# Gathering expert rows by an indirect transfer instead of by one-hot products, in a two-layer mLSTM/gMLP trunk with eight experts

## The chip, the cores and the metric

The kernel runs on one core of a Trainium2 chip. The metric is device time in microseconds (us) of one execution. Before the change the median of 3 runs is 1413.86 us (1410.31 to 1414.2). All rows shown come from one profiled execution of 1411.31 us.

## The reference, cut to what matters

Two layers over 256 tokens of 1024 channels, in float32. Each layer has a mixer, then a channel mixer. In the first layer the channel mixer is a dense SwiGLU, in the second one a SwiGLU over 8 experts of which each token takes 2. The change touches only the second one and the router ahead of it:

```python
logits = t @ w_router                       # t: 256 x 1024, normalised rows
top_v, top_i = lax.top_k(logits, 2)
gate = softmax(top_v)
combine = sum(one_hot(top_i, 8) * gate[..., None], axis=1)
for e in range(8):
    out = out + combine[:, e:e+1] * swiglu(t, w1[e], w3[e], w2[e])   # 1024 -> 3584 -> 1024
```

## The kernel before, in words

`SEQ` is 256 tokens, kept as `NT` = 2 tiles of 128 partitions. Each float32 product of the heavy kind is done as three fp32r products of split operands: ScalarE copies a tile to a high part (`high13`, `high2`), VectorE subtracts to get a low part (`low13`, `low2`), and TensorE does high·high, high·low and low·high.

**Weights.** SyncE loads w1/w3 tiles of 1 MB (1024 KB, `load_expert`, L446) into a ring `w13` of 4; GpSimd loads w2 tiles of 512 KB (`load_w2`, L551) into a ring `w2` of 4. A slot is released when VectorE has made the low part of its tile. An expert has `N13` = 28 tiles of w1/w3 and `N2` = 28 of w2.

**One step per expert.** A step j handles up to `PASS` = 128 rows of one expert. For c from 0 to 27 TensorE does `up(j, c)` (12 matmuls of 512 columns, L1750) and, `LAG` = 5 items behind, `down(j, c-5)` (6 matmuls, L1771). Each four items end in `turn` (4 transposes of the SwiGLU product, L1758). `product`, `turned_low` and `turned_high` are the VectorE and ScalarE parts of it. The first five `up` of step j+1 are interleaved with the last five `down` of step j: this is the boundary between two steps. The loop runs steps 0 to 6, and step 7 follows with `last=True`; a second pass over the experts runs only if some expert has over 128 rows.

**Which rows an expert gets.** The router gives each picked token a slot number in its expert. VectorE turns this into a one-hot matrix of 128 tokens x 128 slots for each token tile (`make_onehot`, L1241). At the boundary TensorE's `gather(j+1)` (L1711) multiplies the normalised rows `xs` by it: 16 float32 matmuls of 128x128x128, each two records in the trace, straight into a transposed result in PSUM. ScalarE (`gathered_high`, L826) and VectorE (`gathered`, L1278) split this into the operands `xsel_h` and `xsel_l` of `up(j+1, ...)`. The one-hot matrix is also transposed (L1790, at item 17) and used by `scatter` (L1725), which adds the expert's output back to the tokens in the next step, at items 6 and 9.

**Order around the change.** Every engine's order is written out by hand, and waits are on semaphores. At the boundary TensorE runs: `down(j, 22)`, `gather(j+1)`, `up(j+1, 0)`, `down(j, 23)`, `turn(j, 6)`, `up(j+1, 1)`, `down(j, 24)`, and so on. VectorE runs: `gathered(j+1)`, `product(j, 6)`, `low13` of tile 1 of step j+1 (L930), `low2`, `turned_low`. ScalarE runs the two `gathered_high`, then `high13` of tile 2 (L602).

**Router.** After the second mixer TensorE transposes the second half of x (`transpose_x(3, 1)`, L1405), does 16 records of router products in two halves (L1687), sums (L1691), 2 filler products (`warm(2)`, L1395), waits for the top-2 pick, computes slot ranks and totals (L1697 to L1701), and does `gather(0)`. ScalarE then copies it, fills `onehotT` and `y_h` with zeros and goes on to step 0.

Of the kernel before, what the change touches and what calls it, by code (L numbers as in the profile page):

```python
# [20 lines left out]
fp32 = mybir.dt.float32  # L21
# [7 lines left out]
P = 128  # L29
# [45 lines left out]
def trunk(nc, x, mix_norm_g, w_in, conv_w, conv_b, w_q, w_k, w_v, w_if, b_if, skip_m,  # L75
# [4 lines left out]
    with ctx:  # L80
# [6 lines left out]

        w13 = [sb(f"w13_{i}", [P, KH, 2, UF]) for i in range(R13)]
# [14 lines left out]
        hT_l = sb("hT_l", [P, KD, SEQ], fp32r)  # L103
        yT_h, yT_l = hT_h, hT_l
        xsel_h, xsel_l = hT_h[:, :, 0:PASS], hT_l[:, :, 0:PASS]
        wqkv = sb("wqkv", [P, 3, H, DH])
        wif = sb("wif", [P, 3 * H, 2 * H])
        GI, CT = 32, 32
        bif = sb("bif", [H, L, 2])
        wspT = sb("wspT", [P, H, P])  # L110
        gvb = sb("gvb", [P, MW])
        wr = sb("wr", [P, KD, E])
        prm = sb("prm", [P, P])
        gate_sum = sb("gate_sum", [P, GI + H])
        logit_sum = sb("logit_sum", [P, E])
        prmT = sb("prmT", [P, NROWS])
        ident = sb("ident", [P, P])
        sel = sb("sel", [H, H, P])
        before = sb("before", [P, P])
        ones_pp = sb("ones_pp", [P, P])  # L120
        neg_half = sb("neg_half", [P, NT * H])
        slot_no = sb("slot_no", [P, PASS])
        expert_no = sb("expert_no", [P, NT, E])

        ss = sb("ss", [P, NT])
        var = sb("var", [P, NT])
        rstd = sb("rstd", [P, NT])


        ARENA = 8896  # L130
# [52 lines left out]
        gT_h = sb("gT_h", [P, 2, SEQ], fp32r)  # L183
        gT_l = sb("gT_l", [P, 2, SEQ], fp32r)
# [3 lines left out]
        onehotT = sb("onehotT", [P, NT, P], fp32r)  # L188
# [4 lines left out]
        logit_part = arena[:, V_AT + KD * CT:V_AT + KD * CT + SEQ]  # L193
        spare = sb("spare", [1, 1])
# [9 lines left out]
        top_i = sb("top_i", [P, NT, 8], u32)  # L204
# [116 lines left out]
        oh_r = sem("onehot_ready")  # L321
        gx_ps = sem("gathered_in_psum")
# [147 lines left out]
        def _(pool):  # L470
            links = [0]

            def link(ins):
# [17 lines left out]
                           channel_multiplier=0, allow_small_or_imprecise_dtypes=True)  # L491
            nc.gpsimd.iota(expert_no[:], pattern=[[0, NT], [1, E]], base=0,
# [77 lines left out]
            for i in range(R2, N2):  # L570
                load_w2(0, 0, i)
            with pool.Fori(1, E) as e:
                for i in range(N2):
                    load_w2(e, e, i)
            pool.wait_ge(route_r, 1)
            last_step = pool.value_load(last_ij[0:1, 0:1], min_val=E - 1, max_val=NJ - 1)
            with pool.If(last_step >= E):
                with pool.Fori(0, E) as e:
                    for i in range(N2):
                        load_w2(e + E, e, i)  # L580
# [323 lines left out]
        def _(dve):  # L904
# [414 lines left out]
            def step(j, last):  # L1319
# [16 lines left out]
                if not last:  # L1336
                    gathered(j + 1)
# [495 lines left out]
```

## Time and profile before

| | |
|---|---|
| median of 3 runs | 1413.86 us (1410.31 to 1414.2) |
| profiled execution, its own time | 1411.31 us |
| span of that execution | 1409.4 us |
| mean granted TensorE clock | 0.988 of full |
| TensorE busy | 1378.2 us, 98% |
| VectorE busy | 1122.4 us, 80% |
| ScalarE busy | 908.2 us, 64% |
| GpSimd busy | 178.9 us, 13% |
| DMA | 417.83 MB, mean 296 GB/s |

Busy time is a union over an engine's instructions; matmuls are pipelined, so a TensorE that is 98% busy need not be at its peak. The span goes from the first to the last instruction. The own time of the execution holds 1.9 us more than the span, around it.

### The profile page before, as it was taken

To read this page: it belongs to the slowest core of one execution; us is meant where nothing else is said; L and a number is where in the kernel's file an instruction comes from. 1 tells how busy PE (TensorE), PEld (TensorE's weight loads), DVE (VectorE), ACT (ScalarE), POOL (GpSimd) and SP (SyncE) were. 2 spreads that over 40 slices of the span, in tenths; PEclk is the share of its full clock that TensorE was granted. 3 is DMA by queue.
4 is the path that set the end of the run, shared out by engine and by line. 5 is a ranking of instruction groups with operands and counts; after the bars stand their busy time and mean duration, and the time that the engine had idled before them with its cause. 6 is when DMAs were issued, how large, how long until landed. Compare 5 with 4: busy or idle time off the path is not lost.

```text
span 1409.4 us, 19049 instructions
## 1 busy us (share of the span) xinstructions
PE 1378.2 (98%) x6434; PEld 1137.1 (81%) x6434; DVE 1122.4 (80%) x1069; ACT 908.2 (64%) x867; POOL 178.9 (13%) x302
## 2 busy tenths in 40 slices
PE   8999999999989999999999999999999999999995
PEld 6878888878778888888888888888888888888883
DVE  6786555556788889888988988898898889889885
ACT  5755444447476767776676777677677766767772
POOL 1311000003211111111111111111111111111110
PEclk9999999999999999999999999999999999999997
DMA  9357556533559999999999999899899989989992
GB/s 303 111 165 269 179 180 206 200 119 110 166 175 359 373 334 365 362 371 337 352 369 336 370 359 368 325 364 374 328 371 363 368 327 357 378 325 373 359 336 75
DMA packets 199582, 417.83 MB, mean 296 GB/s; under 512 B 13132, under 2 KB 39860, under 8 KB 199540
## 3 DMA queue, kind: packets, MB, share of 16 engines
q1 hardware_dynamic: 163844, 287.99, 58.3%
q0 software_dynamic: 35504, 129.25, 24.1%
q8 instruction: 24, 0.39, 0.1%
q14 instruction: 18, 0.15, 0.0%
q10 hardware_dynamic: 192, 0.05, 0.0%
HBM read 416.21 MB, written 1.05 MB: 296 GB/s over the span
## 4 chain that ended last, share of the span: by engine, by line
PE 94%; DVE 2%; issue 2%; POOL 1%; ACT 1%; POOLq 0%; DVEq 0%; ACTq 0%
PE pb L1750 43%; PE pb L1771 21%; PE pb L1389 21%; PE pb L1711 2%; PE pb L1758 2%; PE pb L1725 1%; PE pb L1481 1%; DVE s13l L930 1%; PE pb L1405 1%; POOL arena L531 1%; PE pb L1615 0%; DVE arena L1113 0%; PE pb L1525 0%; PE pb L1395 0%; PE pb L1513 0%
## 5 line engine op out<-in xcount | busy, mean ns | idle before, releaser
L930 DVE TENSOR_TENSOR s13l<-w,s13h 128x2048 fp32r<-128x2048 f32 x269 | 614.6, 2285 | 22.0 <-ACT s13h L602 15.6
L602 ACT ACTIVATE s13h<-w 128x2048 fp32r<-128x2048 f32 x269 | 513.1, 1913 | 37.0 <-DMA w<-in_moe_w 36.0
L1750 PE MATMUL pb<-s13h,hT_h 128*128 128x512 f32 x896 | 355.2, 396 | 0.1
L1750 PE MATMUL pb<-s13h,hT_l 128*128 128x512 f32 x896 | 349.4, 390 | 0.0
L1750 PE MATMUL pb<-s13l,hT_h 128*128 128x512 f32 x896 | 349.0, 389 | 0.0
L936 DVE TENSOR_TENSOR s2l<-w,s2h 128x1024 fp32r<-128x1024 f32 x246 | 299.9, 1219 | 14.2 <-PE pb L1389 12.6
L609 ACT ACTIVATE s2h<-w 128x1024 fp32r<-128x1024 f32 x246 | 257.1, 1051 | 6.3 <-DMA w<-in_moe_w 6.3
L551 POOL DMA_DIRECT2D w<-in_moe_w x224 | 118.4, 529 | 901.6 <-DVE s2l L936 888.7
L1750 PEld LDWEIGHTS pb<-s13h,hT_l 128*128 128x128 f32 x896 | 168.1, 188 | 36.3
L1750 PEld LDWEIGHTS pb<-s13h,hT_h 128*128 128x128 f32 x896 | 168.4, 188 | 34.4 <-DVE s13l L930 0.7
L1750 PEld LDWEIGHTS pb<-s13l,hT_h 128*128 128x128 f32 x896 | 168.5, 188 | 33.5
L853 ACT ACTIVATE gT_h<-pb 128x512 fp32r<-128x512 f32 x56 | 33.5, 599 | 184.8 <-PE pb L1758 184.8
L1389 PE MATMUL pb<-s13h,hT_h 128*128 128x512 f32 (+1 forms) x368 | 147.4, 400 | 4.8 <-DVE s13l L972 2.0
L1389 PE MATMUL pb<-s13h,hT_l 128*128 128x512 f32 (+1 forms) x368 | 143.9, 391 | 0.0
L1389 PE MATMUL pb<-s13l,hT_h 128*128 128x512 f32 (+1 forms) x368 | 143.6, 390 | 0.0
L1771 PE MATMUL pb<-s2h,gT_h 128*128 128x512 f32 x448 | 139.8, 393 | 1.5 <-DVE gT_l L1310 1.5
L1771 PE MATMUL pb<-s2h,gT_l 128*128 128x512 f32 x448 | 139.7, 393 | 0.0
L1771 PE MATMUL pb<-s2l,gT_h 128*128 128x512 f32 x448 | 138.4, 390 | 0.0
L1771 PEld LDWEIGHTS pb<-s2l,gT_h 128*128 128x128 f32 x448 | 84.1, 188 | 19.3
L1771 PEld LDWEIGHTS pb<-s2h,gT_h 128*128 128x128 f32 x448 | 84.0, 188 | 19.1 <-issue 1.7
L1310 DVE TENSOR_TENSOR gT_l<-pb,gT_h 128x512 fp32r<-128x512 f32 x56 | 38.7, 690 | 76.1 <-ACT gT_h L853 76.1
L1771 PEld LDWEIGHTS pb<-s2h,gT_l 128*128 128x128 f32 x448 | 84.2, 188 | 17.8
(246 smaller groups left out, 1124.3 us busy)
## 6 DMA issues: line engine op xcount, KB each, us to landing
w<-in_moe_w SPq DMA_DIRECT2D x224, 1024.0 KB
w<-in_moe_w POOLq DMA_DIRECT2D x224, 512.0 KB, 6.6
w<-in_dense_w SPq DMA_DIRECT2D x40, 512.0 KB
w<-in_w_in SPq DMA_DIRECT2D x15, 1024.0 KB
w<-in_dense_w POOLq DMA_DIRECT2D x21, 512.0 KB, 5.6
w<-in_w_out SPq DMA_DIRECT2D x8, 1024.0 KB
w<-in_dense_w SPq DMA_DIRECT2D x4, 384.0 KB
x_sb<-in_x SPq DMA_DIRECT2D x2, 512.0 KB, 4.7
```

Source lines behind the costliest of these rows:

```text
L551: pool.dma_start(w2[n][:], moe_w2[0, bass.ds(e, 1), i * P:(i + 1) * P, :] .rearrange("a p d -> p (a d)")).then_inc(w2_rdy[n], 16)
L602: nc.scalar.activation(s13h[:, n % HI], w13_wide[n % R13], ACT.Copy).then_inc(w13_hi, 1)
L609: nc.scalar.activation(s2h[:, m % HI], w2[m % R2][:], ACT.Copy).then_inc(w2_hi, 1)
L853: nc.scalar.activation(eT_h, pb[:, 6, :].rearrange("p (b s) -> p b s", b=4), ACT.Copy).then_inc(gTh_r, 1)
L930: V.tensor_tensor(s13l[:, n % LO], w13_wide[n % R13], s13h[:, n % HI].bitcast(fp32), ALU.subtract).then_inc(w13_lo, 1)
L936: V.tensor_tensor(s2l[:, m % LO], w2[m % R2][:], s2h[:, m % HI].bitcast(fp32), ALU.subtract).then_inc(w2_lo, 1)
L1310: V.tensor_tensor(eT_l, pb[:, 6, :].rearrange("p (b s) -> p b s", b=4), eT_h.bitcast(fp32), ALU.subtract).then_inc(egT_r, 1)
L1389: ins = mm(out, x[a], w[b], start=start and i == 0, stop=stop and i == 2)
L1711: ins = mm(pb[:, 2 + i, (k % 4) * PASS:(k % 4 + 1) * PASS], xs[:, t, k * P:(k + 1) * P], onehot[:, t, :], start=t == 0, stop=t == NT - 1)
L1750: ins = mm(pb[:, q // 2, :], y[:, x, :], v[:, k, :], start=x == 0 and i == 0, stop=x == KD - 1 and i == 2)
L1758: ins = nc.tensor.transpose(pb[:, 6, i * P:(i + 1) * P], m_g[:, i * P:(i + 1) * P], ident[:])
L1771: ins = mm(pb[:, 4 + half, :], g[:, m % 4, :], w[:, half * 512:(half + 1) * 512], start=m == 0 and i == 0, stop=m == N2 - 1 and i == 2)
```

## The change

1. SBUF tensors are declared in another order, and the arena shrinks from 8896 to 8864 floats.
2. Router: the transposes of the second half of x are issued after the first half of the router products; filler products go from 2 to 2 + 4 + 2, into another PSUM bank.
3. ScalarE stores both tiles of the normalised rows `xs` to a DRAM tensor `x_rows` (2 x 512 KB), after the zero fills that follow `gather(0)`. GpSimd waits for both stores before it loads w2 tiles from the fifth on.
4. In each step but the last, TensorE multiplies the next one-hot matrix with the token numbers (4 records with one column, at item 14); VectorE copies the 128 numbers (item 15); GpSimd, after its load of w2 tile 17 (its 18th item counted from one), issues an indirect DMA that reads 128 rows of 4 KB from `x_rows` into `xg`. To allow this the one-hot transposes move from item 17 to 10, ScalarE's copy of them from 18 to 11, and `make_onehot` from 20 to 12.
5. At the boundary, `gather(j+1)` (32 records) becomes `turn_rows(j+1)`: 8 transposes of `xg`. `gather(0)` stays.
6. At the boundary TensorE does `down(j, 23)` before `up(j+1, 0)`, and VectorE does `product(j, 6)` before `gathered(j+1)`.

Cut: the rest of the reordered declarations, the new semaphores, and unchanged lines.

```diff
@@ -85,6 +85,17 @@
+        GI, CT = 32, 32
+        wif = sb("wif", [P, 3 * H, 2 * H])
+        prm = sb("prm", [P, P])
+        prmT = sb("prmT", [P, NROWS])
+        wr = sb("wr", [P, KD, E])
+        gate_sum = sb("gate_sum", [P, GI + H])
+        logit_sum = sb("logit_sum", [P, E])
+        neg_half = sb("neg_half", [P, NT * H])
+        expert_no = sb("expert_no", [P, NT, E])
+        top_i = sb("top_i", [P, NT, 8], u32)
...
-        ARENA = 8896
+        ARENA = 8864
...
-        top_i = sb("top_i", [P, NT, 8], u32)
+        x_rows = nc.dram_tensor("x_rows", (SEQ, D), fp32, kind="Internal").ap()
+        xg = xT.rearrange("p k s -> p (k s)")[:, 0:D]
+        token_no = sb("token_no", [P, NT])
+        token_at = sb("token_at", [P, 1], i32)
...
+            nc.gpsimd.iota(token_no[:], pattern=[[P, NT]], base=0,
+                           channel_multiplier=1, allow_small_or_imprecise_dtypes=True)
...
-            for i in range(R2, N2):
-                load_w2(0, 0, i)
-            with pool.Fori(1, E) as e:
-                for i in range(N2):
-                    load_w2(e, e, i)
+            def gather_rows():
+                pool.indirect_dma_start(out=xg, out_offset=None, in_=x_rows,
+                                        in_offset=bass.IndirectOffsetOnAxis(ap=token_at[:, 0:1], axis=0)
+                                        ).then_inc(s_xg, 16)
+            def load_down(j, e, first=0, gather=True):
+                for i in range(first, N2):
+                    if gather and i == 17:
+                        pool.wait_ge(ix_r, j + 1)
+                    load_w2(j, e, i)
+                    if gather and i == 17:
+                        gather_rows()
+            pool.wait_ge(s_rows, 16 * NT)
+            load_down(0, 0, first=R2)
+            with pool.Fori(1, E - 1) as e:
+                load_down(e, e)
+            load_down(E - 1, E - 1, gather=False)
             pool.wait_ge(route_r, 1)
             last_step = pool.value_load(last_ij[0:1, 0:1], min_val=E - 1, max_val=NJ - 1)
             with pool.If(last_step >= E):
-                with pool.Fori(0, E) as e:
-                    for i in range(N2):
-                        load_w2(e + E, e, i)
+                pool.wait_ge(ix_r, E)
+                gather_rows()
+                with pool.Fori(0, E - 1) as e:
+                    load_down(e + E, e)
+                load_down(2 * E - 1, E - 1, gather=False)
...
+            act.wait_ge(xs_a, 1)
+            act.wait_ge(xs_d, 1)
+            for t in range(NT):
+                act.dma_start(x_rows[t * P:(t + 1) * P, :], xs[:, t, :]).then_inc(s_rows, 16)
...
-                    if c == 18:
+                    if c == 11:
                         act.wait_ge(ohT_ps, j + 1)
                         nc.scalar.activation(onehotT[:], pb[:, 7, 0:NT * P].rearrange("p (t c) -> p t c", t=NT),
                                              ACT.Copy).then_inc(ohT_r, 1)
...
-                    if c == 20 and not last:
+                    if c == 12 and not last:
                         dve.wait_ge(ohT_ps, j + 1)
                         make_onehot(j + 1)
+                    if c == 15 and not last:
+                        dve.wait_ge(ix_ps, j + 1)
+                        V.tensor_copy(token_at[:], pb[:, 7, 2 * P:2 * P + 1]).then_inc(ix_r, 1)
+                product(j, NB - 1)
                 if not last:
                     gathered(j + 1)
                 for c in range(LAG):
-                    if c == 0:
-                        product(j, NB - 1)
                     if c == 1:
...
-            def warm(times):
+            def warm(times, bank=6):
                 for i in range(times):
-                    mm(pb[:, 6, 0:P], ident[:], ones_pp[:], start=True, stop=True)
...
-            transpose_x(3, 1)
             pe.wait_ge(wrg_r, 1)
             for half in range(2):
+                if half:
+                    transpose_x(3, 1)
+                    warm(2, bank=2)
                 pe.wait_ge(xT_a, half + 1)
...
-            warm(2)
+            warm(4, bank=2)
             pe.wait_ge(pick_r, 1)
...
             ins.then_inc(tot_ps, 1)
+            warm(2, bank=2)
...
+            def turn_rows(j):
+                pe.wait_ge(s_xg, 16 * j)
+                for i in range(2):
+                    for k in range(4 * i, 4 * i + 4):
+                        ins = nc.tensor.transpose(pb[:, 2 + i, (k % 4) * PASS:(k % 4 + 1) * PASS],
+                                                  xg[:, k * P:(k + 1) * P], ident[:])
                     ins.then_inc(gx_ps, 1)
...
-                    if c == 17:
+                    if c == 10:
                         for t in range(NT):
                             ins = nc.tensor.transpose(pb[:, 7, t * P:(t + 1) * P], onehot[:, t, :], ident[:])
                         ins.then_inc(ohT_ps, 1)
                     if c % 4 == 0:
                         turn(j, c // 4 - 1)
+                    if c == 14 and not last:
+                        pe.wait_ge(oh_r, j + 2)
+                        for t in range(NT):
+                            ins = mm(pb[:, 7, 2 * P:2 * P + 1], onehot[:, t, :], token_no[:, t:t + 1],
+                                     start=t == 0, stop=t == NT - 1)
+                        ins.then_inc(ix_ps, 1)
                 if not last:
                     pe.wait_ge(x_moe, j * NT + NT)
-                    gather(j + 1)
+                    turn_rows(j + 1)
                 for c in range(LAG):
+                    if c == 0:
+                        down(j, N2 - LAG)
                     if not last:
                         up(j + 1, c)
-                    down(j, N2 - LAG + c)
                     if c == 0:
                         turn(j, NB - 1)
+                    else:
+                        down(j, N2 - LAG + c)
                 if not last:
```

## Rows read from the trace of the kernel before

**Rows 1.** the page: busy time of each engine and number of instructions.

```profile
PE 1378.2 (98%) x6434; PEld 1137.1 (81%) x6434; DVE 1122.4 (80%) x1069; ACT 908.2 (64%) x867; POOL 178.9 (13%) x302
```

**Rows 2.** stretches (us, busy us of engines, clock, DMA share, GB/s).

```profile
515.40:639.20 123.80, 123.80 (x576) 102.64 (x575) 108.13 (x80) 87.72 (x75) 14.45 (x29) 1.00 0.97 356
530.00:560.00 30.00, 30.00 (x137) 24.74 (x136) 27.15 (x23) 20.57 (x19) 3.70 (x7) 1.00 1.02 376
645.00:650.00 5.00, 5.00 (x25) 4.10 (x25) 5.00 (x4) 3.79 (x5) 0.53 (x1) 1.00 0.35 90
394.00:401.40 7.40, 6.23 (x35) 6.13 (x35) 6.37 (x22) 6.88 (x7) 0.00 (x0) 0.54 0.01 2
```

**Rows 3.** L1711 in the first and the last of seven boundaries: ns, starts.

```profile
L1711 PE MATMUL pb<-arena,xs x32: 270/275/275, 515.4 to 518.9; 128*128 128x128 f32 x32
...
L1711 PE MATMUL pb<-arena,xs x32: 270/275/275, 1258.2 to 1261.6; 128*128 128x128 f32 x32
```

**Rows 4.** timeline of TensorE at a boundary: start us, us.

```profile
515.40 3.73 PE L1711 MATMUL pb<-arena,xs 128*128 128x128 f32 x32
518.89 0.48 PE L1750 MATMUL pb<-s13h,hT_h 128*128 128x512 f32 x1
...
521.71 0.62 PE L1771 MATMUL pb<-s2h,gT_h 128*128 128x512 f32 x2
...
523.09 0.60 PE L1758 MATMUL pb<-ident,arena 128*128 128x128 f32 x4
523.45 0.48 PE L1750 MATMUL pb<-s13h,hT_h 128*128 128x512 f32 x1
```

**Rows 5.** timeline of ScalarE and VectorE there; idle before in brackets.

```profile
517.38 0.60 ACT L826 ACTIVATE hT_h<-pb 128x512 fp32r<-128x512 f32 x1 [4.79 <-PE pb L1711]
...
513.38 1.22 DVE L936 TENSOR_TENSOR s2l<-w,s2h 128x1024 fp32r<-128x1024 f32 x1
518.01 0.69 DVE L1278 TENSOR_TENSOR hT_l<-pb,hT_h 128x512 fp32r<-128x512 f32 x1 [3.42 <-ACT hT_h L826]
...
520.41 0.69 DVE L1305 TENSOR_TENSOR arena<-arena,pb 128x512 f32<-128x512 f32 x1
521.01 2.29 DVE L930 TENSOR_TENSOR s13l<-w,s13h 128x2048 fp32r<-128x2048 f32 x1
```

**Rows 6.** timeline of TensorE, transposes of x and the router.

```profile
383.53 1.03 PE L1405 MATMUL pb<-ident,x_sb 128*128 128x128 f32 x8
384.32 0.48 PE L1389 MATMUL pb<-s13h,hT_h 128*128 128x512 f32 x1
...
391.23 0.61 PE L1691 MATMUL pb<-logit_sum,arena 128*128 128x8 f32 x4 [0.54 <-DVE arena L1156]
391.69 0.69 PE L1395 MATMUL pb<-ones_pp,ident 128*128 128x128 f32 x4
...
395.68 6.52 PE L1711 MATMUL pb<-arena,xs 128*128 128x128 f32 x32 [1.17 <-DVE arena L1241]
401.95 0.47 PE L1750 MATMUL pb<-s13h,hT_h 128*128 128x512 f32 x1
```

**Rows 7.** timeline of ScalarE and VectorE after the router.

```profile
400.34 0.58 ACT L826 ACTIVATE hT_h<-pb 128x512 fp32r<-128x512 f32 x1
...
401.02 0.69 DVE L1278 TENSOR_TENSOR hT_l<-pb,hT_h 128x512 fp32r<-128x512 f32 x1
```

**Rows 8.** timeline of GpSimd mid-step.

```profile
601.69 0.53 POOL L551 DMA_DIRECT2D w<-in_moe_w  x1 [2.81 <-DVE s2l L936]
```

**Rows 9.** the DMA issues: number, size, median us from issue to landing.

```profile
w<-in_moe_w POOLq DMA_DIRECT2D x224, 512.0 KB, 6.6
...
out<-x_sb SPq DMA_DIRECT2D x2, 512.0 KB, 2.7
```

**Rows 10.** the waits: total us, times, longest.

```profile
ACT s13h L602 <- DMA w<-in_moe_w: 36.0, 40, 4.0
```

**Rows 11.** timeline of ScalarE at the start, its own DMA issues.

```profile
1.88 0.58 ACTq L617 DMA_DIRECT2D prm<-in_conv_b  x1
```

More of the change, by code:

```diff
@@ L103, in trunk @@
         hT_l = sb("hT_l", [P, KD, SEQ], fp32r)
+        gT_h = sb("gT_h", [P, 2, SEQ], fp32r)
+        gT_l = sb("gT_l", [P, 2, SEQ], fp32r)
+        onehotT = sb("onehotT", [P, NT, P], fp32r)
+        ident = sb("ident", [P, P])
+        before = sb("before", [P, P])
+        ones_pp = sb("ones_pp", [P, P])
+        slot_no = sb("slot_no", [P, PASS])
         yT_h, yT_l = hT_h, hT_l
@@ L106, in trunk @@
         wqkv = sb("wqkv", [P, 3, H, DH])
-        wif = sb("wif", [P, 3 * H, 2 * H])
-        GI, CT = 32, 32
-        bif = sb("bif", [H, L, 2])
         wspT = sb("wspT", [P, H, P])
         gvb = sb("gvb", [P, MW])
[L112 to L117, printed above, removed]
-        sel = sb("sel", [H, H, P])
[L119 to L127, printed above, removed]
-        ARENA = 8896
+        sel = sb("sel", [H, H, P])
+        ARENA = 8864
         arena = sb("arena", [P, ARENA])
@@ L182, in trunk @@
         m_g = carve(2 * UF)
-        gT_h = sb("gT_h", [P, 2, SEQ], fp32r)
-        gT_l = sb("gT_l", [P, 2, SEQ], fp32r)
         y_h, y_l = hT_h[:, :, PASS:SEQ], hT_l[:, :, PASS:SEQ]
-        onehotT = sb("onehotT", [P, NT, P], fp32r)
         eT_h, eT_l = (g[:].rearrange("p b s -> p (b s)").rearrange("p (b s) -> p b s", s=PASS) for g in (gT_h, gT_l))
@@ L193, in trunk @@
         logit_part = arena[:, V_AT + KD * CT:V_AT + KD * CT + SEQ]
+        bif = sb("bif", [H, L, 2])
+        ss = sb("ss", [P, NT])
+        var = sb("var", [P, NT])
+        rstd = sb("rstd", [P, NT])
         spare = sb("spare", [1, 1])
@@ L321, in trunk @@
         oh_r = sem("onehot_ready")
+        s_rows = sem("normalised_rows_stored")
+        ix_ps = sem("token_numbers_in_psum")
+        ix_r = sem("token_numbers_ready")
+        s_xg = sem("rows_gathered")
         gx_ps = sem("gathered_in_psum")
@@ L1390, in mm3 @@
                 return ins
-            def warm(times):
+            def warm(times, bank=6):
                 for i in range(times):
-                    mm(pb[:, 6, 0:P], ident[:], ones_pp[:], start=True, stop=True)
+                    mm(pb[:, bank, 0:P], ident[:], ones_pp[:], start=True, stop=True)
             def transpose_x(n, half):
@@ L1713, in gather @@
                                      start=t == 0, stop=t == NT - 1)
+                    ins.then_inc(gx_ps, 1)
+            def turn_rows(j):
[4 more added lines that the diff above has]
+                                                  xg[:, k * P:(k + 1) * P], ident[:])
                     ins.then_inc(gx_ps, 1)
```

## The prediction, made before the result was known

> **What bounds the kernel now.** I read the page first. TensorE is busy 98% of the span and no other engine above 80% [rows 1], so I asked of the view of stretches whether it ever waits in the expert loop. It does not: in one whole step (515.40 to 639.20 us) it is busy 123.80 of 123.80 us at the full granted clock [rows 2]. The gather at the boundary starts at 515.4 in the first of seven boundaries and at 1258.2 in the last [rows 3], which is 742.8 us for six steps, 123.8 us each, the same as the one looked at. So the loop runs at TensorE's pace, and an item of TensorE's list that goes away there shortens the loop by its own length, if what follows is ready. Second in line are the DMA engines: in that step their share is 0.97 at 356 GB/s, in its middle 1.02 at 376 GB/s, and only just after a boundary do they rest (0.35) [rows 2].
>
> **The boundary.** Removed: 32 records of `gather`, from 515.40 to the next instruction's start at 518.89, so 3.49 us [rows 4]. Added there: 8 transposes of `xg`. The nearest rows are 4 transposes of an arena tile, 523.09 to 523.45, 0.36 us, so 0.72 for 8 [rows 4], and 8 transposes of x, 383.53 to 384.32, 0.79 us [rows 6]. I take 0.75. Added at item 14: 4 records with one column. Four records with 8 columns take 391.23 to 391.69, 0.46 us [rows 6]; below, four at the pace of the transposes take 0.36. The first 512-column matmul after a short one costs a little more than its neighbours, under 0.1 us; this second break in the stream is new, so I take 0.55 (0.36 to 0.60). Net per boundary: 3.49 - 0.75 - 0.55 = 2.19 us, in seven boundaries 15.3 us (ends: 3.49 - 0.79 - 0.60 = 2.10, so 14.7, and 3.49 - 0.72 - 0.36 = 2.41, so 16.9).
>
> **Is what follows ready?** Today ScalarE starts on the first half of the gathered rows at 517.38 for 0.60 us, VectorE at 518.01 for 0.69, done at 518.70, and TensorE takes `up` at 518.89 [rows 4, 5]: the second half of the gather covers this chain. With transposes, the first half ends 0.36 us after 515.40. ScalarE starts 0.23 us after a half's end (517.38 against 515.40 + 1.75), so at 515.99, and VectorE ends 1.32 us later as today (518.70 - 517.38), at 517.31. TensorE by then does the second four transposes to 516.15 and `down(j, 23)`, 6 matmuls from 521.71 to 523.09, 1.38 us [rows 4], to 517.53. The moved `down` is thus what covers the chain, with 0.2 us to spare; if I am late by some tenths it costs 0.3 us in each boundary, 2 us in all. Without it `up` would wait 1.25 us.
>
> Next is VectorE's `low13` of tile 1. Today it starts at 521.01, after `product` at 520.41, and ends at 523.30 for an `up` at 523.45, so TensorE's next need is already tight [rows 4, 5]. `product` waits only for `up(j, 27)` and now goes ahead of `gathered`, where VectorE waited 3.42 us [rows 5]. Then `gathered` ends at 518.0, `low13` at 520.3, and TensorE comes to that `up` at 517.53 + 2.72 (12 matmuls at 0.227 us, which is 1.38 for 6 less the pause) + 0.36 = 520.6. It holds by 0.3 us. ScalarE's copies of the next tiles start 2.3 us earlier; its waits for a weight transfer were 36.0 us in 40 times over the whole kernel, 0.9 us each [rows 10], and none reached TensorE in the step shown.
>
> **Earlier one-hot work** (items 10 to 12 for 17 to 20). It is the same work at the same place in a group of four items for `make_onehot` (12 for 20), where VectorE waits for a turn anyway; ScalarE's copy may wait for TensorE some tenths. The added VectorE copy is 0.2 us. TensorE's wait at item 14 is for a one-hot made two items, 8 us, before. I cost all of it at 0 (0 to 0.2 us a step if a cover fails).
>
> **GpSimd and its queue.** GpSimd has 2.81 us idle ahead of the next load and each load holds it 0.53 us [rows 8]. The new wait for the token numbers (item 15) stands before the load of tile 17, which itself waits for VectorE's item 17, so it adds nothing. How long an indirect issue holds GpSimd no row shows; at the least 0.53 us as a plain load, at the most I allow 5 us. Behind it stands the load of tile 18, and ScalarE waits for that. A w2 load lands 6.6 us after issue [rows 9]; in the written order it has about three items of 18 matmuls, 12.3 us, from the release of its slot to its use, so a delay up to some 2.8 + 3 us is hidden. Cost 0. The gathered rows have ten items, 40 us, to land against 6.6.
>
> The rows show 0.53 us for every issue although VectorE is subtracting two SBUF tensors nearly all that time [rows 8]. The Trainium skill, GPSIMD Engine Reference, section Key points, warns that GpSimd shares its SBUF interfaces with VectorE and that instructions with two SBUF inputs contend. By that rule an indirect issue, which must also read 128 indices, could be stretched; by the row it is not, and I leave the sum as it is.
>
> **The stores of the rows.** Two issues on ScalarE's queue, 0.58 us for the longest of its kind [rows 11], so 1.2 us at most. The output's stores of 512 KB land in 2.7 us [rows 9]. They go out a few us after 401.7; the first w2 load that must wait for them is not free before VectorE has used tile 0 of w2, which stands behind four `up` of 2.72 us. Hidden; 0 (up to 2 us if weights late by 1 MB reach TensorE in step 0).
>
> **Router.** `gather(0)` takes 395.68 to 401.95, 6.27 us, nearly twice the 3.49 us of the boundary [rows 6, 4]: the granted clock is 0.54 over 394.0 to 401.4 [rows 2], mostly the level of 1.2 GHz, after stretches in which TensorE waited for VectorE. More filler products may keep it at 2.4 GHz. The gain is small all the same: ScalarE starts on the result only at 400.34, with no wait before it, because it was splitting weights, and VectorE's part follows at 401.02 for 0.69 us, ended at 401.71 [rows 7], 0.24 us ahead of the first `up`. After that the tiles 1 to 3 gain up to another 0.7 us. I take 0.5 (0 to 1.0). The fillers stand ahead of waits for VectorE, such as the 1.17 us before `gather(0)` [rows 6], and are shorter than these. Layout: every operand buffer of the heavy matmuls shows the same pace today, so 0, and no row bounds it better than 1 us either way.
>
> **Sum.** 15.3 + 0.5 = 15.8 us. The profiled execution's own time is 1411.31 us (span 1409.4 and 1.9 around it), so 1395.5. It lies 2.6 us under the median of 1413.86, which gives 1398.1 from there. The two bases average 1396.8; I write 1396.5.
>
> **Rivals.**
>
> *The transfers become the bound, partly.* A step moves 28 x (1024 + 512) KB = 44.04 MB, with the gather 44.56 MB. At the new 121.6 us this asks 366 GB/s. For: mid-step the share is already 1.02, and 376 / 1.02 = 369 GB/s at share 1.00, so only 0.7% is left [rows 2]. Against: the resting time after a boundary comes from VectorE's pause, which the change shortens, and over 30 us the engines did move 376. If they reach 363 GB/s a step is 122.8 us, the gain 1.0 x 7 + 0.5 = 7.5, the time 1405.
>
> *The transfers become the bound, and the kernel is slower.* Same place, other price: if the 356 GB/s of a whole step are what the core gets, not what it asks for [rows 2], a step takes 44.56 / 0.356 = 125.2 us, 1.4 us longer, in seven 9.8 us: 1423. It decides below 44.56 / 123.8 = 360 GB/s. For it: 356 in the step shown. Against: TensorE never waited in it.
>
> The Trainium skill, DMA: Bandwidth & Descriptors, section Bandwidth, puts the HBM limit of one core at about 358 GB/s and says it binds for HBM to SBUF. By that a step would take 124.5 us and the kernel would be 5 us slower. The 376 GB/s over 30 us in the trace speak against it [rows 2].
>
> *The indirect issue is slow.* If GpSimd, or the rows' landing on the queue it shares with w2, holds tile 18 back by more than the 5.8 us above, each further us is a us of TensorE in seven steps. A hold of 7 us gives 1.2 x 7 = 8.4 back: 1405. For: software issue, 128 separate addresses. Against: the slack.
>
> *The boundary chain is longer than I count.* 0.5 us of wait in each boundary before `up(j+1, 0)` or `up(j+1, 1)`: 3.5 back, 1400.
>
> **How the numbers follow.** The forecast 0.62, the long chain 0.12, transfers partly 0.12, slow issue 0.05, transfers and slower 0.07, something else near no change 0.02. A measurement of this kernel tells about 0.3% from none, 4.2 us. The first four are all faster: 0.91, from which I take 0.05 for prices worse than named; faster 0.86, same 0.06, slower 0.08. The forecast alone spans 1392 to 1400 (ends 14.7 and 16.9 + 1.0 on either base). The range goes down to 1390 for a clock gain that reaches further and up to 1408 to hold the two partial cases.
>
> **What would show it.** Right: L1711 gone from the boundaries, 8 transposes in about 0.75 us, the step 121.6 us, no wait of TensorE, DMA share about 1.0 at 366 GB/s. Wrong: TensorE waiting in the loop for VectorE's `low13`, itself behind ScalarE waiting for a w transfer (transfers), or for w2 at items 18 to 22 (issue); `up(j+1, 0)` over 2.2 us behind the first transpose (chain); granted clock still half at the router.

## The result, and the profile after

| | before | after |
|---|---|---|
| median of 4 runs | 1412.09 us (1409.1 to 1414.2) | 1386.22 us (1385.01 to 1389.62) |
| profiled execution, its own time | 1411.31 | 1385.34 |
| span | 1409.4 | 1383.5 |
| one step of the expert loop | 123.79 | 121.11 |

The ratio is 0.9826 with the interval 0.9807 to 0.9844: 25.9 us less by the medians, 25.97 by the profiled executions. The prediction gave 1396.5 with the range 1390 to 1408. The direction was right and the size was not: the kernel is 10 us faster than predicted, and outside the range.

The two traces say where the 25.97 us lie. The page after, engines' busy time:

```profile
PE 1356.1 (98%) x6306; PEld 1119.5 (81%) x6306; DVE 1122.4 (81%) x1076; ACT 909.9 (66%) x867; POOL 188.2 (14%) x310
```

TensorE has 22.1 us less work than in [rows 1], VectorE as much as before, ScalarE 1.7 us more.

Stretches after: one step of the loop, and the router (us; busy us of TensorE, weight load, VectorE, ScalarE, GpSimd; clock; DMA share; GB/s):

```profile
512.10:633.20 121.10, 121.10 (x555) 100.33 (x554) 108.13 (x81) 88.18 (x75) 15.90 (x30) 1.00 0.99 368
391.90:395.30 3.40, 3.04 (x15) 2.78 (x15) 2.49 (x14) 3.37 (x5) 0.00 (x0) 0.50 0.02 5
```

As in [rows 2] TensorE is busy in all of the step at the full clock, and the step is shorter. So the whole gain of the loop is work that TensorE no longer does, or does at a better pace. The transposes that take the place of [rows 3], in the first and the last boundary (ns, least/median/most; first and last start):

```profile
L1758 PE MATMUL pb<-ident,arena x8: 271/272/273, 512.1 to 512.9; 128*128 128x128 f32 x8
...
L1758 PE MATMUL pb<-ident,arena x8: 271/272/273, 1238.8 to 1239.5; 128*128 128x128 f32 x8
```

The first and the last of the seven boundaries lie 726.7 us apart where they lay 742.8 apart: 16.1 us in six steps.

| part of the span | before | after | less |
|---|---|---|---|
| start to the first `up` of step 0 | 401.95 | 398.94 | 3.0 |
| step 0 | 116.94 | 115.44 | 1.5 |
| steps 1 to 6, each | 123.79 | 121.11 | 6 x 2.68 = 16.1 |
| step 7, from its first `up` to its last `down` | 128.24 | 126.26 | 2.0 |
| last `down` to the end | 19.49 | 16.20 | 3.3 |

Together 25.9. The prediction had 15.3 for the loop, 0.5 for the router and nothing for the rest. The loop gave 19.6, the end 3.3 and the start 3.0. The experiments split the loop's 19.6 into the 15.3 of the boundary and 4.2 of the layout (with layout alone, below).

TensorE at the first boundary after, and its four products with the token numbers at item 14 (start, us, xcount):

```profile
512.11 1.03 PE L1758 MATMUL pb<-ident,arena 128*128 128x128 f32 x8
512.90 0.71 PE L1817 MATMUL pb<-s2h,gT_h 128*128 128x512 f32 x2
513.45 0.62 PE L1817 MATMUL pb<-s2l,gT_h 128*128 128x512 f32 x2
513.91 0.63 PE L1817 MATMUL pb<-s2h,gT_l 128*128 128x512 f32 x2
514.38 0.40 PE L1796 MATMUL pb<-s13h,hT_h 128*128 128x512 f32 x1
...
517.13 0.60 PE L1804 MATMUL pb<-ident,arena 128*128 128x128 f32 x4
517.48 0.47 PE L1796 MATMUL pb<-s13h,hT_h 128*128 128x512 f32 x1
...
457.12 0.50 PE L1843 MATMUL pb<-token_no,arena 128*128 128x1 f32 x4
457.49 0.49 PE L1796 MATMUL pb<-s13h,hT_h 128*128 128x512 f32 x1
```

From start to start, the eight transposes cost 512.90 - 512.11 = 0.79 us, the four products 0.37. No line has a bracket, so TensorE waits for nothing. `up(j+1, 0)` starts 2.27 us after the first transpose. Compare [rows 4]. VectorE there, with ScalarE's one line that begins the chain:

```profile
512.75 1.09 ACT L854 ACTIVATE hT_h<-pb 128x512 fp32r<-128x512 f32 x2 [2.90 <-PE pb L1758]
...
513.38 1.29 DVE L1310 TENSOR_TENSOR hT_l<-pb,hT_h 128x512 fp32r<-128x512 f32 x2 [1.42 <-ACT hT_h L854]
514.58 2.28 DVE L962 TENSOR_TENSOR s13l<-w,s13h 128x2048 fp32r<-128x2048 f32 x1
```

VectorE's 3.42 us of waiting for the gather [rows 5] are now 1.42. Its `low13` ends at 514.58 + 2.28 = 516.86, and the `up` that needs it starts at 517.48: 0.6 us to spare.

GpSimd after, mid-step, and its DMA issues with two others:

```profile
592.84 0.53 POOL L562 DMA_DIRECT2D w<-in_moe_w  x1 [5.83 <-DVE s2l L968]
593.80 1.45 POOL L583 DMA_INDIRECT arena<-x_rows,token_at  x1 [0.43 <-issue]
596.18 0.55 POOL L562 DMA_DIRECT2D w<-in_moe_w  x1 [0.94 <-DVE s2l L968]
...
w<-in_moe_w POOLq DMA_DIRECT2D x224, 512.0 KB, 6.5
x_rows<-xs ACTq DMA_DIRECT2D x2, 512.0 KB, 5.7
arena<-x_rows,token_at POOLq DMA_INDIRECT x7, 8.3
```

The indirect issue holds GpSimd 1.45 us here (1.45 to 1.74 in seven) against 0.53 for a plain load [rows 8], and its rows land after 8.3 us. The next load, at 596.18, still waited 0.94 us for VectorE: GpSimd was free first.

### The profile page after: what moved, and what is told of

The parts are those of the page before. It is cut to its first block, busy times and chain, and to the rows that moved or that the text cites. A ratio compares the mean times of both kernels' runs of the same rounds, so it can differ in the third digit from the quotient of the medians.

```text
span 1383.5 us, 18740 instructions
## 1 busy us (share of the span) xinstructions
PE 1356.1 (98%) x6306; PEld 1119.5 (81%) x6306; DVE 1122.4 (81%) x1076; ACT 909.9 (66%) x867; POOL 188.2 (14%) x310
## 4 chain that ended last, share of the span: by engine, by line
PE 93%; issue 2%; DVE 2%; POOL 1%; ACT 1%; POOLq 0%; DVEq 0%; ACTq 0%
PE pb L1796 44%; PE pb L1817 21%; PE pb L1423 21%; PE pb L1804 2%; PE pb L1771 1%; PE pb L1515 1%; DVE s13l L962 1%; POOL arena L542 1%; PE pb L1439 0%; PE pb L1758 0%; PE pb L1649 0%; DVE s2l L968 0%; PE pb L1559 0%; PE pb L1429 0%; DVE arena L1145 0%
## 5 line engine op out<-in xcount | busy, mean ns | idle before, releaser
L630 ACT ACTIVATE s13h<-w 128x2048 fp32r<-128x2048 f32 x269 | 513.5, 1915 | 53.1 <-DMA w<-in_moe_w 52.3
```

What stands on the lines that cost most here:

```text
L630: nc.scalar.activation(s13h[:, n % HI], w13_wide[n % R13], ACT.Copy).then_inc(w13_hi, 1)
```

## The experiments

Each kernel was run in rounds with the kernel before on the same chip; a ratio is to that one, with its 95% interval. "Step" is the distance of two boundaries in the trace, the mean of the six distances between seven boundaries. Expectations stand as they were written ahead of each run; their letters name the theories of that moment.

**The parts of the change**

*Layout alone.* The kernel before with the change's declarations and nothing else:

```
-        ARENA = 8896
+        ARENA = 8864        # and sb(...) lines in the order of the change
```

> The kernel before with only the new declaration order (the arena at 8864 floats, gT_h, gT_l, onehotT and the arena now start on a multiple of 128 bytes in a partition, where they stood 64 bytes off one; s13, s2 and hT keep such a start). Theory A (start addresses matter to TensorE): `down` goes from 1.15 to 1.13 us between its first and last matmul, a step is 0.3 to 0.45 us shorter, 3 to 4 us in all with the dense layer; ratio 0.997 to 0.998. Theory B (layout does nothing, as predicted): ratio 1.000 within 0.1%, `down` still 1.15. Both: the gather stays at 3.49 us.

1403.81 us, ratio 0.9949 (0.9934 to 0.9964), step 123.30. The layout, costed at 0, is worth 5 to 9 us. The loop's part is 0.49 us in each of six steps, 0.74 in step 0 and 0.52 in the last, 4.2 together. Theory A had the direction, but its 3 to 4 us were too few.

*All but the layout.* The change with the declarations of before (arena of 8864):

> The changed kernel with the declaration order of before (arena 8864 floats, 64 bytes off a multiple of 128, as gT and onehotT). Theory A: boundary 2.3 us shorter than before, `down` at 1.15 us, 16 us gained in the seven boundaries and nothing from the layout: 1394 to 1397 us, ratio about 0.988. Theory B: all the gain is the gather's: ratio 0.983 as in the full change.

1402.50 us, 0.9933 (0.9915 to 0.9951), step 122.68. Neither theory had this time. The two parts don't add up: here the same instructions take 1.57 us a step more than in the change, three times the 0.49 that the layout gave by itself. An item (12 `up` and 6 `down`) took 4.15 us here and 4.08 in the change, with TensorE never waiting in the loop. So a matmul's pace depends on something in the addresses.

*The old order of the router.* One filler group of 2 for the 2 + 4 + 2, transposes of x first:

```
+            transpose_x(3, 1)
...
-            warm(4, bank=2)
+            warm(2)
```

> The changed kernel with the router order and the two filler products of before. Theory: the router part brings 0 to 0.5 us, 1386 to 1387 us; the clock may fall to half during gather(0), and the first `up` of step 0 still comes about 0.2 us after VectorE's part, which ScalarE's weight copies set. Rival: the fillers keep the clock and bring 3 us: 1389.

1385.13 us, 0.9818 (0.9801 to 0.9835), against 1386.22 for the change: the router's new order brings nothing that can be measured.

*`down(j, 23)` behind `up(j+1, 0)` again.* The cover of the chain taken away:

```
-                    if c == 0:
-                        down(j, N2 - LAG)
...
+                    down(j, N2 - LAG + c)
```

> The changed kernel with `up(j+1, 0)` ahead of `down(j, 23)` again on TensorE. Theory: TensorE waits 1.1 to 1.3 us at each of seven boundaries for VectorE's low part of the gathered rows, 8 to 9 us in all: 1394 to 1395. Rival: later items have slack that takes it up (`low13` of tile 1 sets the next start): only 0.3 us a boundary, 1388.

1395.86 us, 0.9894 (0.9876 to 0.9912), step 122.43. TensorE at its boundary:

```profile
513.20 1.03 PE L1758 MATMUL pb<-ident,arena 128*128 128x128 f32 x8
515.28 0.49 PE L1796 MATMUL pb<-s13h,hT_h 128*128 128x512 f32 x1 [1.05 <-DVE hT_l L1310]
```

The bracket is the chain, uncovered: 1.05 us of waiting, 1.32 us longer a step.

*That move alone*, with the old gather, on the new layout:

> The kernel before with the new layout and only item 6 of the change, `down(j, 23)` ahead of `up(j+1, 0)` and `product` ahead of `gathered`. Theory: the product by the one-hot matrix already covers the chain, so steps stay at 123.3 us and the time at 1403.8. Rival: the swap frees a wait by itself, up to 0.3 us a step, 1401.7. End: unchanged code length on TensorE, the 3.6 us stay.

1403.06 us, 0.9943 (0.9927 to 0.996), step 123.30, as layout alone. The move pays only where the transposes are short; with the gather, its second half covered the chain.

*The old gather in TensorE, all else of the change:*

```
-                    turn_rows(j + 1)
+                    pe.wait_ge(s_xg, 16 * (j + 1))
+                    gather(j + 1)
```

> The changed kernel, layout, indirect transfer and swap included, but with the product by the one-hot matrix back at the boundary in place of the 8 transposes. Theory: the boundary is 3.49 - 0.79 = 2.7 us longer, steps 123.8 us, 7 x 2.7 = 18.9 us above the changed kernel, 1405. Rival (the transposes are not where the gain is): under 10 us above it. On the end: if TensorE's longer boundary code is what keeps the closing barrier waiting, the 3.6 us come back as well, 1408.7.

1403.53 us, 0.995 (0.9933 to 0.9967), step 123.81: 2.70 us longer than the change, which is what transposes for gather give in one step. Against layout alone it is 0.51 longer: that is the price of what the change adds to TensorE between the boundaries.

*Two indirect transfers for one.* A second one into `xT`'s next 1024 columns, so twice the bytes and issues:

```
+                for i in range(1, 2):
+                    pool.indirect_dma_start(out=xT...[:, D:2 * D], ...)
```

> The changed kernel with the indirect transfer of 512 KB issued twice in each step, the first time into a part of the arena that nobody reads; 45.1 MB a step, 372 GB/s at 121.1 us, and GpSimd held 1.6 us longer. Theory: both are still hidden, steps of 121.1 to 121.3 us, 1386 to 1388. Rival (the DMA engines are at their end at 368 GB/s): a step takes 45.1 / 0.368 = 122.5 us, 1396.

1386.57 us, 0.9828 (0.9811 to 0.9844), step 121.42. A stretch of its first steps, GpSimd in it, and the only two waits of TensorE in the loop:

```profile
512.10:633.20 121.10, 121.10 (x555) 100.30 (x554) 108.28 (x82) 89.03 (x76) 19.17 (x30) 1.00 1.00 374
```

```profile
595.34 1.26 POOL L584 DMA_INDIRECT arena<-x_rows,token_at  x1 [0.30 <-issue]
596.91 3.02 POOL L587 DMA_INDIRECT arena<-x_rows,token_at  x1 [0.31 <-issue]
599.93 0.59 POOL L562 DMA_DIRECT2D w<-in_moe_w  x1
600.86 0.56 POOL L562 DMA_DIRECT2D w<-in_moe_w  x1 [0.35 <-issue]
```

```profile
1111.52 0.49 PE L1800 MATMUL pb<-s13h,hT_h 128*128 128x512 f32 x1 [0.44 <-DVE s13l L966]
...
1233.71 0.50 PE L1800 MATMUL pb<-s13h,hT_h 128*128 128x512 f32 x1 [0.47 <-DVE s13l L966]
```

The DMA engines moved 374 GB/s over 121 us, so 368 was not their end. GpSimd was held 4.3 us by the two issues (the load at 599.93 has no bracket: now it came late). The first four of the six steps are as long as in the change, 121.11 or 121.12 us. The last two took 121.90 and 122.18: once in each TensorE waited, 0.44 and 0.47 us, for VectorE's `low13`. Some 14 us ahead of each, ScalarE had begun `high13` of a tile after waiting 2.47 and 3.30 us for its weights, and VectorE then waited 1.46 and 1.75 us for ScalarE, a wait that the change does not have. So the median hardly moves, but here both covers are used up at times; whether the bytes or the hold of GpSimd did it, no run parts.

**What in the addresses?**

Buffers are laid out in the order of their declarations, so their start addresses in a partition can be added up. Two matmuls matter: `up` has hT as the stationary operand and the weights s13 as the moving one, `down` has gT and s2. Before, gT starts 192 bytes (modulo 256) past s2; in the change 0 bytes; in the change with the old declarations 64, because that kernel has the smaller arena. For hT past s13 it is 0 in all three. Two theories: R, that the distance between the two operands counts, and M, that gT's own place counts.

*gT moved by 64 bytes* in the change (small tensors declared ahead of it):

> The changed kernel with gT_h and gT_l alone moved 64 bytes off a multiple of 128; onehotT, ident and the arena keep theirs. Theory A1 (the stationary operand of `down` is what counts): `down` back to 1.15 us between first and last matmul, the time 3 us above the changed kernel. Theory A2 (the arena or onehotT counts): `down` stays at 1.13. Theory B: no difference, 1386.

1400.54 us, 0.9929 (0.9909 to 0.9949), step 122.63: 1.5 us a step for 64 bytes, with the same instructions. Theory A1 had the direction, but 3 us for the kernel where it lost 14. `down` by form (busy us, mean ns of one, idle before), the change and then this kernel:

```profile
L1817 PE MATMUL pb<-s2h,gT_h 128*128 128x512 f32 x448 | 138.9, 391 | 1.5 <-DVE gT_l L1342 1.5
L1817 PE MATMUL pb<-s2h,gT_l 128*128 128x512 f32 x448 | 138.3, 390 | 0.0
```

```profile
L1817 PE MATMUL pb<-s2h,gT_h 128*128 128x512 f32 x448 | 141.7, 397 | 1.5 <-DVE gT_l L1342 1.5
...
L1817 PE MATMUL pb<-s2h,gT_l 128*128 128x512 f32 x448 | 140.7, 395 | 0.0
```

5 or 6 ns in the mean look small, but a step has 168 matmuls of `down`, so they are about 0.95 us of the 1.5. Where the rest lies is seen from one item's `down` to the next, in the change and then here:

```profile
581.46 0.61 PE L1817 MATMUL pb<-s2h,gT_h 128*128 128x512 f32 x2
...
582.82 0.39 PE L1796 MATMUL pb<-s13h,hT_h 128*128 128x512 f32 x1
...
585.54 0.62 PE L1817 MATMUL pb<-s2h,gT_h 128*128 128x512 f32 x2
```

```profile
583.75 0.63 PE L1817 MATMUL pb<-s2h,gT_h 128*128 128x512 f32 x2
...
585.14 0.39 PE L1796 MATMUL pb<-s13h,hT_h 128*128 128x512 f32 x1
...
587.89 0.63 PE L1817 MATMUL pb<-s2h,gT_h 128*128 128x512 f32 x2
```

4.08 against 4.14 us an item. The six `down` take 1.36 us in the change and 1.39 here, the 12 `up` behind them 2.72 and 2.75. So a good third of the loss lies in `up`, whose operands kept their distance of 0. The first six distances of its starts behind a slow `down` are 228 to 236 ns (medians over the items), the rest 227. In the change an `up` behind a `turn` does something alike: its first distance is 314 ns, the next six are 231, 234, 235, 229, 231 and 231, the rest 227. So the price of a pair does not fall on that pair's own matmuls alone.

*The kernel before with an arena of 8864*, which brings gT from 192 to 64 bytes past s2, and moves with it only the one-hot copy and the small tensors declared behind the arena:

> The kernel before with the arena 32 floats (128 bytes) smaller and nothing else: gT_h, gT_l and onehotT stay 64 bytes off a multiple of 128, but stand at the very addresses that they have in the changed kernel with the old layout, where an item took 4.15 us and not 4.09. Theory P (the address alone sets the price): items 4.15 us, `down` 1.17 us inside, a step 1.5 us longer than before, the kernel about 12 us slower than before, 1423. Theory Q (the price depends on what else the loop does, which the gather changed): nothing changes, 4.09 and 1411.

1420.63 us, 1.007 (1.0055 to 1.0085), step 125.01. 128 bytes, in an otherwise unchanged kernel, cost 10 us by the ratio. Theory P had it, with 12. This is also the right partner of "all but the layout", which has the same distances: 125.01 - 122.68 = 2.33 us for the boundary, near the 2.19 between layout alone and the change.

*gT 192 and 320 bytes (modulo 512) past s2*, two kernels that tell R's modulus from M:

> The changed kernel with gT_h and gT_l declared behind the arena, at 192 bytes past a multiple of 512 by the order of the declarations, while s2, hT and the rest stand on multiples of 512. Before, gT stood at 320 past one and paid little (4.09 us an item against 4.08); at 192 and at 64 it paid more (4.15). Theory M (the place modulo 512 counts): 4.15, 1398 to 1400. Theory R (the distance to the other operands counts, which was 192 before): 4.09, 1388.

> As gT_at192 with six small tensors ahead of gT instead of two, so that it stands 320 bytes past a multiple of 512, as in the kernel before. Theory M: items 4.09, 1388 to 1390. Theory R: 4.15, 1398 to 1400.

At 192: 1389.58 us, 0.9862 (0.9841 to 0.9882), step 121.44. At 320, which is 64 modulo 256: 1402.49, 0.9937 (0.9915 to 0.9959), step 122.63, the same as at 64. At 192 gT's own address is 64 modulo 256, where the two slow kernels with the old declarations have it too; yet this one is only 0.3 us a step off the best. That speaks for R.

*Everything moved by 64 bytes*, so that no operand keeps its place and all keep their distance:

```
+        token_no = sb("token_no", [P, NT])      # ahead of all the rest
+        token_at = sb("token_at", [P, 1], i32)
```

> The changed kernel with two small tensors at the very front, so that every large tensor, the stationary and the moving operands alike, starts 64 bytes off a multiple of 128. Theory R (the distance of the two operands modulo 256 counts, here 0): matmuls 227 ns apart in `up` and `down`, step 121.1 us, 1386. Rival (each operand must itself start on a multiple of 128): both `up` and `down` pay, over 1410.

1385.54 us, 0.9813 (0.9797 to 0.9829), step 121.12. M falls: moving all operands together changes nothing, moving one against the others does.

*Two more distances, 32 and 224:*

> gT behind the arena at a distance of 32 bytes (modulo 256) from s2. Distances seen so far in `down`: 0 gives 227 ns a matmul, 64 gives 231 to 236, 128 gives 230 to 241, 192 gives 226 to 232. Theory R: a distance of 32 costs too, between 0 and the price of 64, step 121.3 to 122.6 us, 1388 to 1400. Rival: only multiples of 64 collide, 32 is free or even faster, 1386.

> As gT_d32 with a distance of 224 bytes. Theory R: between the prices of 192 and of 0, step 121.1 to 121.45 us, 1386 to 1390. Rival: as 32 from the other side, the same price as 32.

At 32: 1398.90 us, 0.9912 (0.9895 to 0.993), step 122.3. At 224: 1403.56, 0.9946 (0.9928 to 0.9963), step 122.87. R, as I had read it, had 121.1 to 121.45 for 224, between the prices of 192 and 0, and missed: by the step, 224 is the dearest of the five. The price does not rise or fall in order with the distance; only the five measured ones are known.

*hT moved by 64 bytes* (with it gT, to 128 past s2), and *s2 moved by 64* (with it hT, to 128 past s13, and gT, to 64 past s2):

> The changed kernel with hT_h and hT_l, the stationary operand of `up`, 64 bytes off a multiple of 128; gT and all else on one. Theory S (a stationary operand that starts off a multiple of 128 bytes slows TensorE's stream): the 12 matmuls of an `up` go from 227 ns apart to between 230 and 236, 2 to 3 us a step for the 28 `up`, 20 to 30 us in all with the mixers: 1405 to 1416. Theory T (it is something of gT's own, such as being written just before): 1386.

> The changed kernel with s2h and s2l, the moving operand of `down`, 64 bytes off; gT and all else on a multiple of 128. Theory S: a moving operand of 512 columns has no such price, `down` stays at 227 ns a matmul and the kernel at 1386. Rival: any operand of TensorE pays, `down` at 231 to 236 and 1.5 us a step, 1398.

1415.43 us, 1.0035 (1.002 to 1.005), step 123.93; and 1411.88, 1.0008 (0.9991 to 1.0024), step 123.48. Theory S, by which only the stationary operand's place counts, had 1386 for the moved s2 and falls. In both the shift moved more than the one pair, so neither isolates `up`; they show that `up` suffers too. With hT 64 bytes past s13, all eleven distances of starts in an `up` behind a `down` are 231 or 236 ns, which are the two values that `down` shows at 64. Its first product in the kernel with hT moved:

```profile
L1796 PE MATMUL pb<-s13h,hT_h 128*128 128x512 f32 x896 | 360.2, 402 | 2.4 <-DVE hT_l L1310 2.4
```

402 ns where the change has 396.

What the runs give for `down`, by the five distances of its starts in the trace (ns, each the median over the items) and the step in a change otherwise the same:

| gT past s2, modulo 256 | starts apart | step | kernels |
|---|---|---|---|
| 0 | 227 | 121.11 | the change; all moved by 64 |
| 192 | 226 to 232 | 121.44 | gT at 192 |
| 32 | 229 to 235 | 122.3 | gT at 32 |
| 64 | 231 to 236 | 122.63 | gT moved by 64; gT at 320 |
| 224 | 231 to 235 | 122.87 | gT at 224 |

The kernel before stood at 192 and was thus near the best: the layout moved 0.49 us a step, and the moved gT alone takes back 0.34 of it. Why the distance counts, no trace shows. Nor do these kernels part s2 from s13 and hT as the buffer that gT's distance counts against: in each kernel of the table the three stand at the same place modulo 256.

**The end of the program**

The closing barrier of SyncE takes 3.6 us less. In the view of SyncE's waits, before and after:

```profile
SPq L80 <- PEq L80: 3.8, 1, 3.8
```

```profile
SPq L80 <- PEq L80: 0.2, 1, 0.2
```

It is 3.8 with layout alone and with the move of `down` alone, 0.2 with all but the layout. Theory C put it down to GpSimd's code, whose loop over the experts now leaves the last one out; theory D to the instructions of the gather.

*That form of the loop, in the kernel before on the new layout:*

```
-            with pool.Fori(1, E) as e:
+            with pool.Fori(1, E - 1) as e:
                 ...
+            for i in range(N2):
+                load_w2(E - 1, E - 1, i)
```

> The kernel before with the new layout, and with GpSimd's w2 loads of the last expert written out behind its loop instead of as the loop's last turn, the same loads in the same order. Before and with the layout alone the program ends 3.6 us after SyncE is done, when GpSimd at last takes part in the closing barrier, 9.1 us after its last multiplication; in every kernel with the gather the program ends at once. Theory C (where GpSimd's code ends decides this): the closing wait goes, 1400 us, 3.6 below the layout alone. Theory D (the gather's instructions do): it stays, 1403.8.

1403.85 us, 0.995 (0.9935 to 0.9966); the wait stays. C falls.

*One indirect transfer* of rows of the input x, ahead of the expert loads and with its result unused, added to the kernel before on the new layout:

> The kernel before with the new layout and one indirect transfer of 512 KB by GpSimd, of rows of the input x to a part of the arena that is free then, ahead of the expert loads; its result isn't used, GpSimd waits for it before its last multiplication. Theory D1 (once an indirect transfer has run, GpSimd reaches the closing barrier sooner after its last multiplication): the wait of 3.6 us behind SyncE's end goes, 1400. Theory D2 (it needs the transfers in the loop, or is set by where other code lies): it stays, 1403.8.

1404.79 us, 0.9955 (0.9938 to 0.9973); the wait stays, 3.9 us. D1 falls: one indirect DMA in the program is not enough.

The kernel with the old gather in TensorE (above) has 0.2: it isn't TensorE's shorter code either. What is left is the stores of the rows, the token numbers, the seven transfers in the loop, and combinations of these with the parts tried alone. Which of them it is stays open.

## Why the prediction was right or wrong, point by point

- **The boundary, 3.49 - 0.75 - 0.55 = 2.19 us: right.** Layout alone has 123.30 us a step, the change 121.11; the difference is 2.19. The parts were 0.79 for the transposes and 0.37 for the four products. What is left of the 1.30 reckoned, 0.14, is what two more breaks in the stream of 512-column matmuls (items 10 and 14) can hold. The kernel with the old gather and all else bears out the sum of the two: it is 0.51 us a step longer than layout alone. In seven boundaries 15.3, as predicted.
- **The chain, covered by `down(j, 23)`: right.** I had `up` 2.13 us after the first transpose (517.53 against 515.40), measured 2.27; without the cover 1.25 us of waiting, where its own figures give 517.31 - 516.15 = 1.16, measured 1.05 and 1.32 in the step. `low13` had 0.6 us to spare, not 0.3. The rival of the longer chain did not come.
- **GpSimd's hold: mis-sized within its bounds, without effect.** I took 0.53 us "by the row it is not [stretched]"; it was 1.45 to 1.74. The warning quoted from the Trainium skill, GPSIMD Engine Reference, section Key points, was thus nearer than the row of a plain load, though no run parts VectorE's share in it from the cost of 128 addresses. The cover, reckoned at 5.8 us, hid it.
- **The transfers: right that they don't bound.** The prediction asked 366 GB/s; the step has 368 at share 0.99, with no wait of TensorE in the loop, so both rivals on the transfers fall. They fall narrowly: with 0.5 MB more a step, 374 GB/s were moved in the first steps, but the last two, at 370, held the two waits of TensorE shown above. The 358 GB/s of the Trainium skill, DMA: Bandwidth & Descriptors, section Bandwidth, is passed by 10 and by 16 GB/s over 121 us by this one core, with TensorE busy throughout. Nearness to the end shows only in ScalarE's waits for weights: 52.3 us in 54 where [rows 10] has 36.0 in 40, none passed on to TensorE.

```profile
ACT s13h L630 <- DMA w<-in_moe_w: 52.3, 54, 3.7
```

- **Stores, one-hot work: 0 and hidden, right.** The rows' stores landed in 5.7 us; no step lost anything.
- **Router, 0.5: 0.** The clock was half for a shorter stretch, 391.9 to 395.3, against [rows 2], and the rows of `gather(0)` went from 6.52 us [rows 6] to 5.04. But the `up` behind it then waited for VectorE, and the kernel with the old order, whose gather falls in the half clock too (0.51 over 393.2 to 396.6), runs in the same time. TensorE there:

```profile
392.75 5.04 PE L1748 MATMUL pb<-arena,xs 128*128 128x128 f32 x32 [0.36 <-DVE arena L1273]
398.94 0.47 PE L1796 MATMUL pb<-s13h,hT_h 128*128 128x512 f32 x1 [1.15 <-DVE hT_l L1310]
```

- **Layout: "every operand buffer of the heavy matmuls shows the same pace today, so 0, and no row bounds it better than 1 us either way": this is the step that failed.** It is worth 7 us by the ratio of layout alone (5 to 9), of which the trace places 4.2 in the loop and 0.6 in the dense stage. Two faults. First, that the buffers show the same pace today says nothing of other addresses: a layout is a new place for the operands of every heavy matmul, and by form there are over 5000 of these (3 x (896 + 448 + 352)), so 1 ns each is 5 us. A bound of 1 us was below the grain of that. Second, the paces were read as the same when they were not quite. `down` before and with layout alone, by form:

```profile
L1771 PE MATMUL pb<-s2h,gT_h 128*128 128x512 f32 x448 | 139.8, 393 | 1.5 <-DVE gT_l L1310 1.5
L1771 PE MATMUL pb<-s2h,gT_l 128*128 128x512 f32 x448 | 139.7, 393 | 0.0
```

```profile
L1772 PE MATMUL pb<-s2h,gT_h 128*128 128x512 f32 x448 | 138.2, 390 | 1.5 <-DVE gT_l L1311 1.5
L1772 PE MATMUL pb<-s2h,gT_l 128*128 128x512 f32 x448 | 138.1, 389 | 0.0
```

  The third form went from 390 to 389, so the mean fell by 2.7 ns, and times 168 a step that is 0.45 us of the 0.49. (From its first to its last start a `down` took 1.148 us before and 1.133 with layout alone.) The kernel before with an arena of 8864 shows the other side: a layout that falls otherwise costs 10 us. Bounds of some 10 us to either side are what these runs would have asked for.
- **The end, not in the sum at all: 3.3 us.** The wait of 3.8 us stood in the view of SyncE's waits before the change; it was never bounded.
- **The start, 3.0 us in the profiled pair: 0.6 of it is the layout's in the dense stage; the rest, 2.4, these runs tie to no part of the change.** The first `up` falls at 398.94 where it fell at 401.95. Three kernels with the new layout and the old order of the router have their first `up` at 398.4 (one indirect transfer), 399.9 (layout alone) and 401.6 (the other form of GpSimd's loop). It goes with the granted clock of a stretch 110 us earlier, here of before and after:

```profile
285.00:292.50 7.50, 7.50 (x21) 4.99 (x20) 1.37 (x2) 0.00 (x0) 0.00 (x0) 0.54 0.34 125
```

```profile
285.00:292.50 7.50, 6.91 (x32) 4.87 (x31) 2.85 (x6) 1.57 (x4) 0.00 (x0) 1.00 0.38 124
```

  It is 0.54 in the kernel at 401.6 too, and 1.00 in the other two. What makes it fall in some of the kernels is open.

So the forecast's 15.8 us was the boundary's 15.3, right, and 0.5 that did not come; the missing 10 are layout (about 4.8 in the trace), the end (3.3) and, in the profiled pair, the rest of the start (2.4). The causes of the last two stay open. Bounds of 10 us to either side for the layout would have taken the range down to where the time fell.

## What to carry to other kernels

A loop in which TensorE is busy all the time shortens by just what is taken from TensorE, and rows of the same shape give that to 0.1 us, if the chain behind it is traced and its cover named. A change of declarations is a change of every matmul: the fastest pace seen here had the stationary and the moving operand of the heavy matmuls at the same address modulo 256, so try that first, and cost a new layout by the number of matmuls times some ns, never at 0. Multiply a difference of a few ns in the means by form by the number of matmuls before calling it the same pace, check it by the distance of starts over a whole item, and look at the end of the program as at any other stage.

## What the runs showed of the hardware

- Matmuls of 512 columns in a stream start 227 ns apart when the start addresses of their two operands are equal modulo 256. In `down` the distances are up to 236 apart at 64 bytes, 235 at 32 and at 224, 232 at 192. Moving all operands by 64 bytes changed nothing. Behind a `down` at 64 bytes the first six distances of an `up` whose own operands are at distance 0 are 228 to 236 too.
- An indirect DMA of 128 rows of 4 KB holds GpSimd 1.45 to 1.74 us and lands in 8.3 us; of two back to back the second held it 3.02.
- One core's DMA engines moved 374 GB/s over 121 us at share 1.00, in a kernel whose last two steps, at 370 GB/s, made TensorE wait 0.44 and 0.47 us.
